# Last slab of a projection and convolution stage made for the latent tokens alone

## What was changed

For the last of the six slabs the stage works on the first part alone, the 512 latent tokens. TensorE leaves out its matmuls on the context tokens, ScalarE the copy from PSUM and the SiLU of them, and VectorE's taps go over 512 columns in place of 772. That part of BC is then not written. The two slabs that go to BC (B and C) leave their loop on ScalarE and VectorE and become straight code, since they differ now. On TensorE they were straight code before.

```diff
@@ -2034,6 +2034,10 @@
     dc0 = K.dve_chain.n
     PARTS = ((0, N_LAT, LAT_AT + PAD), (N_LAT, N_CTX, CTX_AT + PAD))
 
+    def needed(n):
+
+        return PARTS[:1] if n == ns - 1 else PARTS
+
     def half_bank(fb, part):
 
         return K.bank[fb][:, :] if part == 0 else K.bank[FB + fb % 2][:, fb // 2 * N_CTX:(fb // 2 + 1) * N_CTX]
@@ -2051,7 +2055,7 @@
 
         @block.scalar
         def _(act):
-            def body(n, back, steps=None):
+            def body(n, back, steps=None, parts=PARTS):
                 split_hi(K, act, st.g0 + n + 1, 0)
                 for fb in range(FB):
                     if fb < FB - 1:
@@ -2059,7 +2063,7 @@
                     else:
                         act.wait_ge(K.w_used.h, 2 * (st.g0 + n) + 2)
                     act.wait_ge(K.conv_done.h, cv0 + FB * (n - 1) + fb + 1)
-                    for part, (t0, w, at) in enumerate(PARTS):
+                    for part, (t0, w, at) in enumerate(parts):
                         ins = act.activation(K.xt[:, fb, at:at + w], half_bank(fb, part), ACT.Copy)
                     ins.then_inc(K.xt_written.h, 1)
                 if steps is not None:
@@ -2071,9 +2075,9 @@
                     if back:
                         act.activation(c, c, ACT.Silu).then_inc(K.silu_done.h, 1)
                     else:
-                        act.activation(K.BC[:, ds(n * FB + (fb - nb * FB), 1), 0:N_LAT], c[:, 0:N_LAT].unsqueeze(1), ACT.Silu)
-                        act.activation(K.BC[:, ds(n * FB + (fb - nb * FB), 1), N_LAT:N_TOK], c[:, CTX_AT:CTX_AT + N_CTX].unsqueeze(1), ACT.Silu)\
-                           .then_inc(K.silu_done.h, 1)
+                        for t0, w, at in parts:
+                            ins = act.activation(K.BC[:, n * FB + fb - nb * FB, t0:t0 + w], c[:, at - PAD:at - PAD + w], ACT.Silu)
+                        ins.then_inc(K.silu_done.h, 1)
                 if back:
                     for t in range(nt):
                         act.wait_ge(K.back_done.h, bt0 + nt * n + t + 1)
@@ -2085,22 +2089,22 @@
             body(0, True, steps)
             with act.Fori(1, nb) as n:
                 body(n, True)
-            with act.Fori(nb, ns) as n:
-                body(n, False)
+            for n in range(nb, ns):
+                body(n, False, parts=needed(n))
 
         @block.vector
         def _(dve):
-            def body(n, back, steps=None):
+            def body(n, back, steps=None, out=OUT):
                 split_lo(K, dve, st.g0 + n + 1, 0)
                 for fb in range(FB):
-                    c = K.conv_out[fb // 2][:, fb % 2, :]
+                    c = K.conv_out[fb // 2][:, fb % 2, 0:out]
                     dve.wait_ge(K.xt_written.h, xw0 + FB * n + fb + 1)
 
                     dve.wait_ge(K.back_done.h, bt0 + nt * (n if back else nb))
                     if not back:
                         dve.wait_ge(K.silu_done.h, si0 + FB * n)
                     for j in range(TAPS):
-                        x = K.xt[:, fb, j:j + OUT]
+                        x = K.xt[:, fb, j:j + out]
                         tap = K.conv_cols[:, ds(n * FB + (fb + 24 * j), 1)]
                         if j == 0:
                             ins = dve.tensor_scalar(c, x, tap, K.vec_cols[:, ds(n * FB + fb, 1)], ALU.mult, ALU.add)
@@ -2123,8 +2127,8 @@
             body(0, True, steps)
             with dve.Fori(1, nb) as n:
                 body(n, True)
-            with dve.Fori(nb, ns) as n:
-                body(n, False)
+            for n in range(nb, ns):
+                body(n, False, out=OUT if len(needed(n)) == 2 else N_LAT)
 
         @block.tensor
         def _(pe):
@@ -2158,14 +2162,14 @@
                             mm = one(0, k, fb, part)
                 mm.then_inc(K.w_used.h, 1)
 
-            def gemm_half(n, h, behind=None):
+            def gemm_half(n, h, behind=None, parts=PARTS):
 
 
                 pe.wait_ge(K.lo_done.h, 2 * (st.g0 + n) + h + 1)
                 for fb in range(FB):
                     if h == 0:
                         pe.wait_ge(K.xt_written.h, xw0 + FB * (n - 1) + fb + 1)
-                    for part, (t0, w, at) in enumerate(PARTS):
+                    for part, (t0, w, at) in enumerate(parts):
                         if part == 1 and h == 0 and fb < 2:
                             pe.wait_ge(K.xt_written.h, xw0 + FB * (n - 1) + fb + 3)
                         if part == 1 and h == 1 and fb >= 2:
@@ -2188,8 +2192,8 @@
                 gemm_half(n, 0, n - 1)
                 gemm_half(n, 1)
             for n in range(nb, ns):
-                gemm_half(n, 0, n - 1 if n == nb else None)
-                gemm_half(n, 1)
+                gemm_half(n, 0, n - 1 if n == nb else None, needed(n))
+                gemm_half(n, 1, parts=needed(n))
     K.mm_done.n += (FB - 1) * ns
     for s in (K.xt_written, K.conv_done, K.silu_done):
         s.n += FB * ns
```

## The program it belongs to

```python
def prep(u):
    z, xbc, dt = jnp.split(u @ w_in, [SSM_D_INNER, SSM_D_INNER + SSM_CONV_DIM], axis=-1)
    xbc = jax.nn.silu(depthwise_conv(xbc, conv_w, conv_b))
    xs, bm, cm = jnp.split(xbc, [SSM_D_INNER, SSM_D_INNER + SSM_GROUPS * SSM_STATE], axis=-1)
...
z_c, x_c, b_c, c_c, dt_c = prep(u_ctx)
z_l, x_l, b_l, c_l, dt_l = prep(u_lat)
_, st_f = ssd_scan(x_c, ..., b_c, c_c, init, need_ctx_out)      # need_ctx_out is False here
yl_f, _ = ssd_scan(x_l, ..., b_l, c_l, st_f, True)

def ssd_scan(xs, dt, a_neg, bm, cm, init_state, with_outputs):
    ...
    states = jnp.einsum('bcsgn,bcgrs,bcsgrp->bcgrpn', bc, decay_states, x_dt)
    ...
    if not with_outputs:
        return None, final_state        # cm is not read
    cb = jnp.einsum('bclgn,bcsgn->bcgls', cc, bc)
    y_off = jnp.einsum('bclgn,bcgrpn,bcgrl->bclgrp', cc, prev_states, jnp.exp(a_cs))
```

## The kernel as it stood

| | |
|---|---|
| device time, median of 3 runs | 3998.24 us (3997.82 to 4001.41) |
| the profiled execution: its time, its span | 3994.2 us, 3992.4 us |
| PE (TensorE matmul) busy | 3734.4 us, 94% |
| DVE (VectorE) busy | 1972.5 us, 49% |
| ACT (ScalarE) busy | 1335.9 us, 33% |
| POOL (GpSimd) busy | 807.8 us, 20% |
| mean granted TensorE clock | 0.98 of full speed |

### One profiled run, no edit

The page is one execution under the profiler, slowest core; times in us unless marked ns, Lnnn a source line. Parts: engine busy times, 40 slices in busy tenths (PEclk is TensorE's granted clock), DMA queues, the critical chain, the costliest instruction groups (busy, mean ns, idle before and its releaser), DMA issues. The chain is left out here.

```text
span 3992.4 us, 54790 instructions
## 1 busy us (share of the span) xinstructions
PE 3734.4 (94%) x20683; PEld 3000.8 (75%) x20683; DVE 1972.5 (49%) x2905; ACT 1335.9 (33%) x2365; POOL 807.8 (20%) x604
## 2 busy tenths in 40 slices
PE   6998899999999899999999999999989988899998
PEld 4775688888878677777776688888878865577886
DVE  5736643333353564333446663333356638746445
ACT  3346532121243454222335422121233324433222
POOL 1500012222122111222220012222110018701222
PEclk9999999999999999999999999999999989999999
DMA  5134223233221212444310023233211230032222
GB/s 177 64 116 127 64 85 120 91 112 109 86 73 63 76 42 85 153 152 149 106 55 1 12 89 124 87 118 103 91 56 63 76 118 14 19 106 94 92 91 71
DMA packets 191734, 352.34 MB, mean 88 GB/s; under 512 B 41980, under 2 KB 43597, under 8 KB 191565
## 3 DMA queue, kind: packets, MB, share of 16 engines
q1 hardware_dynamic: 183789, 333.48, 25.5%
q10 hardware_dynamic: 7792, 16.78, 1.1%
HBM read 341.71 MB, written 16.92 MB: 90 GB/s over the span
## 5 line engine op out<-in xcount | busy, mean ns | idle before, releaser
L568 POOL TENSOR_TENSOR x<-x,scaled_buf 128x512 f32<-128x512 f32 (+1 forms) x360 | 465.3, 1298 | 2296.6 <-DVE scaled_buf L560 2295.9
L129 DVE TENSOR_TENSOR w_lo<-raw,w_hi 128x2048 fp32r<-128x2048 f32 x198 | 459.1, 2319 | 789.3 <-ACT w_hi L123 774.9
L123 ACT ACTIVATE w_hi<-raw 128x2048 fp32r<-128x2048 f32 x197 | 377.1, 1914 | 1206.3 <-PE psum L385 1203.9
L383 PE MATMUL psum<-hT_hi,w_hi 128*128 128x256 f32 (+1 forms) x1920 | 677.8, 353 | 3.1 <-issue 1.7
L384 PE MATMUL psum<-hT_lo,w_hi 128*128 128x256 f32 (+1 forms) x1920 | 674.5, 351 | 0.0
L385 PE MATMUL psum<-hT_hi,w_lo 128*128 128x256 f32 (+1 forms) x1920 | 674.1, 351 | 0.0
L383 PE MATMUL psum<-w_hi,uT_hi 128*128 128x512 f32 x1280 | 505.7, 395 | 17.7 <-DVE uT_lo L639 17.7
L560 DVE TENSOR_TENSOR scaled_buf<-psum,gate 128x512 f32<-128x512 f32 x360 | 246.6, 690 | 512.3 <-PE psum L385 478.7
L385 PE MATMUL psum<-w_hi,uT_lo 128*128 128x512 f32 x1280 | 499.3, 390 | 0.0
L384 PE MATMUL psum<-w_lo,uT_hi 128*128 128x512 f32 x1280 | 498.9, 390 | 0.0
L383 PE MATMUL psum<-w_hi,hT_hi 128*128 128x512 f32 x1072 | 420.6, 392 | 9.3 <-ACT qkv L1232 5.9
(11 more groups left out here) (277 smaller groups left out, 4742.9 us busy)
## 6 DMA issues: line engine op xcount, KB each, us to landing
mod_wide<-in_w_mod SPq DMA_DIRECT2D x24, 3072.0 KB, 10.6
raw<-in_w_mlp SPq DMA_DIRECT2D x64, 1024.0 KB, 5.2
raw<-in_ff_w SPq DMA_DIRECT2D x64, 1024.0 KB, 5.3
raw<-in_ssm_w_in SPq DMA_DIRECT2D x20, 1024.0 KB, 5.1
mod_slab<-in_w_mod SPq DMA_DIRECT2D x8, 2048.0 KB, 8.0
raw<-in_b_w_qkv SPq DMA_DIRECT2D x12, 1024.0 KB, 5.1
raw<-in_a_w_qkv SPq DMA_DIRECT2D x11, 1024.0 KB, 5.1
mod_first<-in_w_mod ACTq DMA_DIRECT2D x4, 2048.0 KB, 17.0
```

The costliest lines, as they stand in the source:

```text
L123: act.activation(K.w_hi[h][:, :, :], K.raw[h][:, :, :], ACT.Copy).then_inc(K.hi_done.h, 1)
L129: dve.tensor_tensor(K.w_lo[h][:, :, :], K.raw[h][:, :, :], K.w_hi[h][:, :, :].bitcast(F32), ALU.subtract).then_inc(K.lo_done.h, 1)
L383: pe.matmul(out, hi_a, hi_w, start=first, stop=False, **check)
L568: pool.tensor_tensor(x, x, K.scaled_buf[:, j % 2, :], ALU.add).then_inc(K.added.h, 1)
```

## Forecast, written ahead of the run

TensorE was taken to set the convolution stage's time, with VectorE close behind. Terms -11.5 (matmuls), +1.1 (new wait) and -1.2 (old wait) gave -11.6 us: 3998.2 to 3986.6 us, range 3983.5 to 3990.5.

## On the chip

Change in run time: -0.36%.

The changed kernel takes 3984.26 us (median of 7 runs, 3977.36 to 3987.12), against 3997.82 us for the kernel before (7 runs, 3994.53 to 4001.41). The ratio is 0.9964, with a 95% interval from 0.9953 to 0.9974. That is a gain of 10 to 19 us, and the medians lie 13.6 us apart. It is clear of the scatter but only 0.36% of the time; by a margin of 2% the two kernels would count as the same.

What follows compares the result with a forecast made beforehand.

Steps and rivals of the forecast that it cites:

- the matmuls: Convolution, last slab: 96 context-column matmuls leave TensorE at 0.12 us each, 11.5 us off, half in each weight half.
- the old wait: z GEMM: TensorE's wait of 1.19 us for w_lo goes because VectorE's blocks become narrower; counted as -1.2 us.
- a new wait of 1.1 us in the middle of the last slab: Last slab's second half: w_lo there only at 3147.4, first half ends at 3146.4; TensorE waits about 1.1 us.
- VectorE just keeps up: Last slab: narrow VectorE blocks take 3.5 to 3.9 us, w_lo for z GEMM at 3167.3 to 3168.9, just in time.
- a VectorE that gained nothing: Case without gain from narrower blocks: w_lo at 3174.4 instead of 3180.9, gain 6.5 us, time 3991.7 us.
- nothing given back behind the stage: Behind the convolution stage nothing has a fixed date, so the whole -11.6 us reaches the kernel time.
- a slower clock behind it: Stages behind: some 40 us more at half rate would cost 20 us, giving 4006 us; slower kernel 0.02.

## Review

### Why the prediction had the direction right and one step wrong

The main cause of the gain is the 96 matmuls of 256 columns that TensorE no longer does in the last slab. Call that slab C and the one before it B. In the profiles the stretch from ScalarE's copy of the last block of B to the first SiLU of the z GEMM, which follows the stage, shrank from 48.56 to 35.47 us, and 11.66 of the 13.09 us are these matmuls. The other 1.43 us are a wait of TensorE that went: a wait for w_lo, the low part of the split weights, which VectorE makes behind its convolution. With the narrow work on VectorE and ScalarE alone, TensorE wide as before, the stretch lost only 1.40 us.

**Right: the matmuls.** The forecast priced 96 matmuls at the distance between the starts of 256-column matmuls, 0.12 us, which gave 11.5 us; it was 11.66 us. Their recorded duration of 0.28 us would have given 27 us, since pipelined matmuls overlap. The Trainium skill, "VectorE: DVE Perf Modes", section on the TRN2 errata, gives a matmul 6 cycles beside its columns, and by that an estimate of 262 / 2.4 = 109 ns for 256 columns and 216 ns for 512. The trace shows more, 121.5 ns and about 227 ns, so the distance in the trace is the number to use.

**Right, somewhat small: the old wait.** I forecast that TensorE's wait of 1.19 us for w_lo in the z GEMM would go, and counted 1.2 us. It went, and was worth 1.4 us. The reason given, narrower blocks, was not needed for it while TensorE was wide: with B and C as straight code and everything at full width the stretch was 47.16 us, 1.40 us less, without that wait. Once TensorE is narrow, they are needed (below). A matmul is recorded with 0.39 us but frees the way for the next after 0.23, which hides 0.16 us of the idle time, and the first one after the pause is recorded with 0.50 us and holds up the next by another 0.1.

**Wrong: a new wait of 1.1 us in the middle of the last slab.** The forecast had TensorE wait 1.1 us between the two weight halves of slab C. I took it that w_lo for the second half would come when it came before, 11.93 us after the copy of B's last block, because VectorE makes it behind the convolution of B, which I held to be unchanged. Its work was, its code was not. The change takes slab B out of a loop too, and a block of it fell from 5.27 to 4.83 us at the same 772 columns. So w_lo was ready after 9.96 us, and TensorE wanted it after 10.96: no wait. The 0.44 us are four gaps of 0.11 us: in the loop a register instruction (57 ns) stands before each of the four taps that wait for the tap before, and runs only when that one has ended; in straight code there is none. With B put back on VectorE as one more pass of the loop over the slabs before it, blocks were 5.26 us, TensorE waited 1.14 us there, and the stretch was 36.91 us in place of 35.47. I had looked at the straight code only for what fetching it might cost, not for what it takes off VectorE. This step is most of the difference between the forecast 11.6 us and the 13.09 us of the trace: without the new wait the sum would have been 12.7 us. The rest is 0.2 us each on the matmuls and the old wait.

**Right in its outcome, by luck in its size: VectorE just keeps up.** The forecast was that a narrow block of C takes 3.5 to 3.9 us in place of 5.27 (by its own terms the upper end is 5.27 - 5 x 260 x 1.11 ns = 3.83), so that w_lo for the z GEMM comes just in time. A block took 3.61 us, but 0.44 us of the fall are the straight code. Narrowing took off 1.22 us (4.83 to 3.61), less than the 1.4 to 1.8 that were counted, and a narrow block in a loop would take about 4.05 us, an estimate from these numbers. With B in the loop w_lo for the z GEMM was ready at 3170.77 and TensorE started on it at 3172.25; with C's four blocks 0.44 us longer too it would have come at about 3172.5, an estimate again: some 0.3 us late. Each of taps two to five fell from 1023 to 752 ns, which is 1.04 ns a column and a fixed part of 219 ns, and the first tap only from 677 to 542 ns. The Trainium skill, "VectorE: DVE Perf Modes", in the same section, says that such operations pay a fixed cost for each instruction besides their columns; the trace agrees, as blocks with 34% fewer columns became only 25% shorter (4.83 to 3.61 us).

In the changed kernel the w_lo behind them was ready at 3170.51, and the matmuls ahead of those that need it ended at 3171.3. With the narrow matmuls alone, VectorE and ScalarE at full width, w_lo came late: TensorE waited 4.14 us, its granted clock then fell to 0.50 for about 3 us, the stretch was 41.52 us and the kernel took 3989.98 us. For a VectorE that gained nothing the forecast was 3991.7 us; it had 5.27 us a block and no spell at half rate.

**Right: nothing given back behind the stage.** The forecast was that what is saved in the stage stays saved, with a slower clock behind it as the main danger. From the first SiLU of z to the end the two profiles have the same 808.35 us. The slower outcome by more time at the half clock did not come: the mean granted clock is 0.980 before and 0.979 after.

The forecast time was 3986.6 us and the measured median is 3984.26 us, inside the range of 3983.5 to 3990.5 although one term of the sum was wrong by all of its 1.1 us. Of the 2.4 us between, 1.5 are the stretch (13.09 against 11.6), 0.4 are the time before, 3998.24 when the forecast was made and 3997.82 with more runs, and the last half microsecond isn't explained. It is small beside the scatter: the profiled execution after the change came to the stage 2.98 us later than the one before it, in code that is the same. The prediction put 0.90 on a faster kernel and 0.08 on the same time. By the interval the kernel is faster. By a margin of 2% the forecast's own 11.6 us (0.3% of the time) and the measured gain both count as the same time, so by that margin the chances lay on the wrong side.

### What to carry to other kernels

When an engine that sets the time gets less work, look at the engine that stands close behind it and follow its hand-over times through the shortened stretch: here VectorE's narrow taps, which gained nothing beyond the straight code while TensorE was wide, kept 6 us of the gain from being lost once it was narrow. When a change turns a loop into straight code, look in the trace for register instructions between operations that wait for each other, and take them off, also where sizes stay: here 0.44 us a block. Price pipelined matmuls by the distance between their starts, and judge a gain of 0.3% by a stretch between two fixed events of the trace.

### What the runs showed of the hardware

- A VectorE block of five taps, 128x772, took 5.27 us in a loop, where the tap's column and the count that is waited for come from registers, and 4.83 us as straight code, with the same duration of the operation itself (1023 ns for taps two to five). The difference is 0.11 us before each of the four taps that wait for the tap before. There the trace has a register instruction of the tap's own line, 57 ns, that starts when the tap before has ended; the one for the count (40 ns) runs under the tap before and costs nothing. Before a block's first tap, which waits for no tap, the loop costs nothing either.
- A loop of one pass behaved as straight code: 4.83 us a block, and no register instruction between the taps.
- After 4.14 us without a matmul the first three matmuls still ran at the full rate; then the granted clock stood at 0.50, the level of 1.2 GHz, for about 3 us of full work, with matmuls of 512 columns 0.42 us apart in place of 0.23, and rose again. After pauses of 1.14 and 1.19 us it stayed at 1.00. The Trainium skill, "TensorE: Matmul & The Clock Gate", section "What's actually happening", says that a gate sets the rate by how busy the engine has been lately, with half rate when it has been idle. This trace agrees: the rate fell behind the long pause and came back with work.
